# Token boundaries of the two largest roles moved by 32, with a partial output tile that overlaps its neighbour

### What is the reference?

```python
h = rms_norm(x, g_in)
(c_q, c_kv, k_pe, z_mla, q_swa, k_swa, v_swa, z_swa, q_mem, z_mem) = split_cols(h @ w_in, IN_SIZES)
# 8 heads, low-rank queries and keys; a query sees all keys of its own and earlier 64-token chunks
y_mla = mla_attention(c_q, c_kv, k_pe, g_q, g_kv, w_uq, w_ukv, cos, sin) * silu(z_mla)
y_swa = swa_attention(q_swa, k_swa, v_swa, sinks, rel_table) * silu(z_swa)   # the last 128 tokens, 8 heads
y_mem = memory_attention(q_mem, rms_norm(mem, g_mem), w_mem_kv) * silu(z_mem)   # 256 memory tokens, 4 heads
y = concat([y_mla, y_swa, y_mem]) @ w_out
return rms_norm(x + y, norm_final)
```

### What was edited?

Role 0 gives its last 32 tokens to role 1. The planner's code for units already works with a stretch that begins or ends inside a tile: role 0 still has 11 tiles in units of 4, 4 and 3, of which the last has 352 query columns instead of 384. Role 1 now begins inside tile 10, so it has nine own tiles instead of eight, in three units with 416, 384 and 256 query columns instead of two with 512, and its rest units cover tiles 0 to 9 instead of 0 to 10. In the output projection the last, partial tile of a role is moved back so that it is full: role 0's takes 128 tokens of which 32 are also in the tile before it, and role 1's takes 64 tokens of which 32 are. Only the rows that are new are stored. A tile of 64 tokens uses the two halves of the output partitions for two column blocks at once; both partial tiles are computed third from the end. The spacing of squares for role 1 goes from 1.2 to 2.0 in TUNE.

```diff
--- before.py
+++ after.py
@@ -23,7 +23,7 @@
     0, 512, 768, 832, 1856, 2368, 2496, 2624, 3136, 3648)
 
 
-ROLES = ((0, 1408), (1408, 1024), (2432, 896), (3328, 768))
+ROLES = ((0, 1376), (1376, 1056), (2432, 896), (3328, 768))
 ROLE_OF = (0, 3, 1, 2)
 NMAX = 11
 
@@ -87,7 +87,7 @@
 
 
 
-TUNE = ((14, 0, 1.2, 3, 8, 6, 1.0, 1), (8, 0, 1.2, 3, 8, 6, 1.0, 0), (10, 4, 2.6, 4, 5, 6, 0.3, 0), (8, 10, 2.6, 4, 7, 6, 0.6, 0))
+TUNE = ((14, 0, 1.2, 3, 8, 6, 1.0, 1), (8, 0, 2.0, 3, 8, 6, 1.0, 0), (10, 4, 2.6, 4, 5, 6, 0.3, 0), (8, 10, 2.6, 4, 7, 6, 0.6, 0))
 
 
 class Plan:
@@ -1150,10 +1150,18 @@
         self.load("sp", self.now, ("gfin",), "gfin", ["gfin"], 1, 1.0)
 
     def half_tile(self, k):
-        return k * 128 + 64 == self.NT
+        return self.NT - k * 128 <= 64
+
+    def tile_at(self, k):
+
+
+        r = min(128, self.NT - 128 * k)
+        full = 64 if r <= 64 else 128
+        return 128 * k - (full - r), full, full - r
 
     def units_in(self, k):
-        return [u for u in range(self.no) if self.O0[u] < k * 128 + 128 and k * 128 < self.O0[u] + self.TQ[u]]
+        a, m, _ = self.tile_at(k)
+        return [u for u in range(self.no) if self.O0[u] < a + m and a < self.O0[u] + self.TQ[u]]
 
     def phase3(self):
         gates = ["gA%d" % p for p in range(4)] + ["gS", "gM"]
@@ -1615,19 +1623,20 @@
             t = R.tiles[n]
             for u in R.units_in(t):
                 w.wait_ge("dve", tick["dve"]["yA", 3, u])
-            rows = [M.t["gA%d" % (a // 2)][:, a % 2, :] for a in range(8)]
-            rows += [M.t[g][:, a, :] for g in ("gS", "gM") for a in range(4)]
+            a = R.tile_at(t)[0]
+            rows = [M.t["gA%d" % (x // 2)][:, x % 2, :] for x in range(8)]
+            rows += [M.t[g][:, x, :] for g in ("gS", "gM") for x in range(4)]
             if R.half_tile(t):
                 for h in range(2):
                     w.wait_ge(*landed["wo", c + 2 * h])
                 for kc in range(16):
                     for h in range(2):
-                        i = mm(M.ps(bs[0], 0, 512, 64 * h, 64 * h + 64), rows[kc][:, t * 128:t * 128 + 64],
+                        i = mm(M.ps(bs[0], 0, 512, 64 * h, 64 * h + 64), rows[kc][:, a:a + 64],
                                M.t["wo%d" % (c + 2 * h)][:, kc, :], kc == 0, kc == 15)
             else:
                 w.wait_ge(*landed["wo", c])
                 for kc in range(16):
-                    i = mm(M.ps(bs[0], 0, 512), rows[kc][:, t * 128:t * 128 + 128], M.t["wo%d" % c][:, kc, :], kc == 0, kc == 15)
+                    i = mm(M.ps(bs[0], 0, 512), rows[kc][:, a:a + 128], M.t["wo%d" % c][:, kc, :], kc == 0, kc == 15)
             i.then_inc(S["pe"], 1)
         else:
             assert False, op
@@ -2318,14 +2327,16 @@
             t, x = R.tiles[i], M.t[R.ring("xo", i)]
             w.wait_ge("dve", tick["dve"]["fin", i, j])
             if R.half_tile(t):
-                e.dma_start(out=dr["out"][t * 128:t * 128 + 64, 1024 * j:1024 * j + 1024],
-                            in_=x[64 * j:64 * j + 64, 0:1024]).then_inc(S[landed[op][0]], 16)
+                skip = R.tile_at(t)[2]
+                e.dma_start(out=dr["out"][t * 128:t * 128 + 64 - skip, 1024 * j:1024 * j + 1024],
+                            in_=x[64 * j + skip:64 * j + 64, 0:1024]).then_inc(S[landed[op][0]], 16)
             elif i == len(R.tiles) - 1:
                 e.dma_start(out=dr["out"][t * 128:t * 128 + 128, 512 * j:512 * j + 512],
                             in_=M.t["xl_%d" % j][:, :]).then_inc(S[landed[op][0]], 16)
             else:
-                e.dma_start(out=dr["out"][t * 128:t * 128 + 128, 1024 * j:1024 * j + 1024],
-                            in_=x[:, 1024 * j:1024 * j + 1024]).then_inc(S[landed[op][0]], 16)
+                skip = R.tile_at(t)[2]
+                e.dma_start(out=dr["out"][t * 128:t * 128 + 128 - skip, 1024 * j:1024 * j + 1024],
+                            in_=x[skip:128, 1024 * j:1024 * j + 1024]).then_inc(S[landed[op][0]], 16)
         else:
             assert False, op
 
@@ -2524,7 +2535,9 @@
         csq[:tq.size] = tq.reshape(-1)
         xo = np.zeros((NMAX, 128, D), f32)
         xo.reshape(128 * NMAX, D)[:n] = xb[own_tok]
-        if n % 128:
+        if n % 128 > 64:
+            xo[n // 128] = xb[own_tok[-128:]]
+        elif n % 128:
             xo[n // 128, 0:64] = xb[own_tok[-64:]].reshape(64, 2, D // 2).transpose(1, 0, 2).reshape(64, D)
         in_maps.append({
             "xu": xu, "xm": xm, "idn": np.eye(128, dtype=f32), "xo": xo, "csk": csk, "csq": csq,
```

### Where does the old version spend its time?

How to read it: one execution, slowest core, us unless ns; L and a number is a source line. 1 busy time by engine, 2 the same in 40 slices (tenths; PEclk the granted TensorE clock), 3 DMA queues, 4 the chain that set the end, 5 groups by cost and what they waited for, 6 DMA issues and landing times.

```text
span 711.8 us, 10333 instructions; the slowest of 8 cores (678.4 to 711.8 us)
## 1 busy us (share of the span) xinstructions
PE 658.4 (92%) x3505; PEld 317.0 (45%) x3562; DVE 389.7 (55%) x648; ACT 348.3 (49%) x545; POOL 43.8 (6%) x82
## 2 busy tenths in 40 slices
PE   2699999999999989999999989889889899999995
PEld 0244555443344556454545534444434344444442
DVE  1549733436565754444556577877788343343344
ACT  1346411014466643677855687787885222222221
POOL 2501011100001011101000000000000000000000
PEclk9999999999999999999999999999999999999998
DMA  8999600531314368819210010101589555333413
GB/s 186 230 247 320 117 24 11 120 60 30 59 30 149 60 103 135 199 31 196 43 29 12 1 42 1 41 1 41 119 212 235 145 178 175 121 152 147 174 60 118
DMA packets 18732, 77.52 MB, mean 109 GB/s; under 512 B 3112, under 2 KB 4328, under 8 KB 15088
## 3 DMA queue, kind: packets, MB, share of 16 engines
q0 software_dynamic: 9248, 45.91, 30.8%
q1 hardware_dynamic: 9424, 30.86, 12.6%
HBM read 94.08 MB, written 11.53 MB: 148 GB/s over the span
## 4 chain that ended last, share of the span: by engine, by line
PE 79%; DMA 5%; issue 5%; ACT 5%; DVE 4%; POOL 1%; SPq 0%; POOLq 0%; DVEq 0%; ACTq 0%
PE psd L1345 79%; DMA wq_r<-wti 3%; DMA w_r<-wmk 2%; DVE gA_r L1836 1%; ACT rim_r L1795 1%; ACT pmb_r L1786 1%; ACT rim_r L1647 1%; ACT V_r L1769 1%; DMA qv_r<-qu_r 1%; DVE rim_r L1836 1%; SPq L2297 0%; DVE acc_r L1836 0%; ACT Qn_r L1769 0%; DVE psd L2036 0%; POOL xs_r L2178 0%
## 5 line engine op out<-in xcount | busy, mean ns | idle before, releaser
L1345 PE MATMUL psd<-x_r,w_r 128*128 128x512 bf16 (+1 forms) x1134 | 234.7, 361 | 1.6 <-issue 0.5
L1345 PEld LDWEIGHTS psd<-x_r,w_r 128*128 128x128 bf16 x1152 | 110.8, 98 | 115.4 <-issue 5.8
L1345 PE MATMUL psd<-wo_r,gA_r 128*128 128x512 bf16 x343 | 83.7, 384 | 2.9 <-DVE xo_r L1836 2.5
L1805 ACT ACTIVATE junk_r<-xo_r 128x512 f32<-128x512 f32 x44 | 27.7, 630 | 117.8 <-DVE xo_r L1836 117.8
L1786 ACT ACTIVATE pmb_r<-psd 128x768 bf16<-128x768 f32 (+2 forms) x80 | 66.7, 874 | 7.4 <-PE psd L1345 6.2
L1836 DVE TENSOR_TENSOR xo_r<-psd,xo_r 128x512 f32<-128x512 f32 x44 | 30.3, 689 | 71.8 <-PE psd L1345 71.8
L1345 PE MATMUL psd<-x_r,wkv_r 128*128 128x512 bf16 (+1 forms) x189 | 42.9, 386 | 19.1 <-DVE x_r L1845 15.6
L1345 PEld LDWEIGHTS psd<-wo_r,gA_r 128*128 128x128 bf16 x352 | 34.6, 99 | 44.5 <-issue 4.1
L1719 ACT ACTIVATE ze_r<-z_r 128x512 f32<-128x512 f32 (+1 forms) x48 | 28.3, 589 | 49.4 <-DVE z_r L1836 49.1
L1836 DVE TENSOR_TENSOR z_r<-psd,r_r 128x512 f32<-128x512 f32 (+1 forms) x48 | 30.5, 641 | 26.8 <-PE psd L1345 26.8
L1345 PE MATMUL psd<-wo_r,gS_r 128*128 128x512 bf16 x172 | 44.8, 380 | 0.2
(11 more groups left out here) (147 smaller groups left out, 813.7 us busy)
## 6 DMA issues: line engine op xcount, KB each, us to landing
w_r<-wti POOLq DMA_DIRECT2D x24, 512.0 KB, 8.2
xo_r<-xo SPq DMA_DIRECT2D x11, 1024.0 KB, 5.2
out<-xo_r SPq DMA_DIRECT2D x20, 512.0 KB, 2.8
xs_r<-xu POOLq DMA_DIRECT2D x8, 1024.0 KB, 27.4
wo_r<-wo POOLq DMA_DIRECT2D x4, 2048.0 KB, 21.5
w_r<-wmk POOLq DMA_DIRECT2D x8, 512.0 KB, 6.9
xs_r<-xu POOLq DMA_DIRECT2D x4, 768.0 KB, 42.6
wkv_r<-wkv POOLq DMA_DIRECT2D x4, 512.0 KB, 19.7
```

Of the source, the lines that this page charges most:

```text
L1345: return e.matmul(out, lhsT=l, rhs=r, start=s0, stop=s1, skip_group_check=True)
L1805: e.activation(out=M.t[R.ring("junk", n)][:, :], in_=x[:, c * 512:c * 512 + 512], func=AF.Square, accum_out=sv[:, c:c + 1]).then_inc(S["ac ...
```

### What were the times without the change?

| what | us |
|---|---|
| median of three runs (lowest, highest) | 716.43 (713.39, 718.49) |
| the profiled execution, its time | 713.38 |
| its slowest core, core 4: span | 711.8 |
| role 0: cores 0 and 4, spans | 708.6 and 711.8 |
| role 3: cores 1 and 5, spans | 696.8 and 698.0 |
| role 1: cores 2 and 6, spans | 678.4 and 678.7 |
| role 2: cores 3 and 7, spans | 699.8 and 700.5 |
| core 4: TensorE busy, VectorE busy, ScalarE busy | 658.4, 389.7, 348.3 |
| core 2: TensorE busy, VectorE busy, ScalarE busy | 620.1, 374.3, 378.0 |

### What was predicted before the run?

TensorE was taken to bound every role: role 0 711.8 - 10.3 = 701.5 us, role 1 678.4 + 24 = 702. Slowest core about 703.5, 8.3 us less; from the median 716.43 that gives 708.0 us, between 703 and 715.

### Did it help?

New time over old: 0.9929, so faster.

The kernel after takes 710.43 us (median of 12 executions; 716.2 us before, also of 12). The ratio is 0.9929, with a 95% interval of 0.99 to 0.9958: 0.7% faster. The profiled execution took 710.0 us, and its slowest core has a span of 708.5 us.

What follows compares the result with a forecast made beforehand.

Steps and rivals of the forecast that it cites:

- role 1 would end level with role 0: Spans of the two roles after the move: role 0 at 701.5 us, role 1 at 702 us.
- the forecast gain of 8.3 us: Whole kernel: slowest of eight cores at about 703.5 us, 8.3 us less; taken from the median 716.43, giving 708.0 us.
- 10.3 us forecast: Role 0, 32 columns less: projection matmuls 6.1 us, attention 3.0, smaller products about 1.2; output projection stays at 11 tiles.
- 0.219 us for a matmul of 512 columns: TensorE price behind the column terms: 10.74 / 49 = 0.219 us, so 32 columns cost 0.0137 us.
- 24 us forecast: Role 1's total growth on TensorE, from 678.4 us to 702 us.
- the 32 columns (10.3): Role 1's projection, attention and smaller products: it gains the same 10.3 us that role 0 loses.
- half an output tile (7): Role 1's output projection: 64 more matmuls of 64 output partitions, overlapping in pairs, about 7 us.
- one tile that moves from rest to own (1.7): Role 1's tiles: one that becomes an own tile instead of a rest tile costs about 1.7 us.
- perhaps 5 us: Role 1's third unit: 28 more attention steps and 448 more, shorter projection matmuls, perhaps 5 us.
- the two DMA waits of 10 us: Role 1's chain: the third unit could cover them, bringing role 1 under 700 us, or they could grow.
- strongest way to the other side: Role 1's third unit brings new waits, 15 us more than counted; role 1 near 717, time 721 us; slower by over 1%: 0.05.

### Why was the prediction right in its direction and too large in its size?

**The main cause.** The time fell by only 0.7% because the slowest core changed. Role 0 lost 11 to 14 us by its 32 tokens, but role 1 gained 28 to 30 us by the same 32 tokens and became the slowest, at 707.8 us in the mean. With role 0's part alone, and role 1 left as it was, the kernel took 701.87 us (ratio 0.9835); with both it takes 710.43 (ratio 0.9929). The prediction had seen that role 1 would end level with role 0, but at 702 us. Its largest chance, 0.56, was on a gain of over 1%; what came is within 1%, to which it gave 0.39.

**How near the number was, and why.** The prediction put the slowest core at 703.5 us; in the profile it needed 708.5, 5.0 us more. The time itself missed by only 2.4 us (708.0 against 710.43), because the forecast gain of 8.3 us was worked out from the spans of an execution of 713.38 us but taken off the median of 716.43. That this hid half of the miss is luck.

**Role 0: 10.3 us forecast, 11 to 14 measured.** The forecast priced 32 columns less in every projection matmul and every attention step at TensorE's pace. Between the two profiles cores 0 and 4 lost 11.3 and 14.2 us. With every matmul taken at its pitch from start to start (an estimate from the records of core 0 before and core 4 after, which are complete), TensorE's work fell from 632.8 to 622.4 us, by 10.4. The mechanism was right, and its size too; the rest of the fall is less waiting. (The forecast's 0.219 us for a matmul of 512 columns is the length of a group divided by its count, which holds the end of the last one; from start to start it is 0.216, and no term moves by more than 0.2 us.) But the time is not a price per token: with 16 of the 32 tokens moved the work fell by half of that, and role 0 stayed at 713.5 us, since its new plan had an 8.3 us wait for the memory tokens, which neither the plan with 1408 nor the one with 1376 tokens has in that place.

**Role 1: 24 us forecast, 28 to 30 measured, and this set the time.** The forecast was the sum of the 32 columns (10.3), half an output tile (7), one tile that moves from rest to own (1.7) and "perhaps 5 us" for the third unit. The step that failed is the last. Cutting role 1's own tiles into three units instead of two, with no token moved, took its span from 677.7 to 693.3 us: 15.6 us. The prediction named the 448 more, shorter projection matmuls and 28 more attention steps that come with the unit. The matmuls are not what it costs. Two matmuls of 256 columns take 2 x 0.109 us and one of 512 takes 0.216, so the 1044 more matmuls of the projection and attention stages cost about 2.6 us. What the prediction left out are pauses of TensorE. In the change as made, attention became 12.9 us longer, of which 4.9 are matmuls at their pitch and 8.0 are pauses (22.7 us before, 30.7 after); in the projection stage work grew by 10.0 us and pauses shrank by 1.3. So the third unit cost about 9 us here (2.6 and 6.7, an estimate), not 5. The other terms held: they and the 2.6 us add up to 21.6, and TensorE's work grew by 21.4.

**The half tile: 7 us forecast, 7.0 us in the trace.** Pairs of matmuls with 64 output partitions each ran side by side, as the rows of before with such matmuls had suggested. Without that tile role 1 ended 4.7 us earlier, and a new wait of 2.5 us for the output weights accounts for the rest.

**Waits: counted at nothing.** The prediction said that the two DMA waits of 10 us in role 1's chain could be covered or grow, and put no new ones into its sum. Of the two, that for the memory tokens went and that for the rest unit's tokens stayed; the new pauses are in attention, where the forecast had looked for none. The prediction also passed over the number that the change moves beside the tokens, the spacing of squares. At 1.6 instead of 2.0, all else equal, the kernel took 717.4 us: 3 MB of residual tiles and final gain, instead of 1 MB, are then loaded beside the output weights, and TensorE waits 7.1 us for the weights on core 2. So 7 us, more than the whole gain of the change, hang on when two loads of 1 MB start: a residual tile 19 us later, the final gain 43 us earlier. That the plan's placement of buffers sets when they may start is argued from the queue's waits, which end on TensorE's attention work, and was not tried by itself.

**What the slower case was said to be.** The forecast's strongest way to the other side was a third unit with waits that cost 15 us more, at 721 us. Of such pauses the change as made had about 7 us more than before. Its neighbours with 1392 tokens (716.3 us) and with spacing 1.6 (717.4 us) came nearer.

**What stays open.** The price of the third unit depends on how the tiles are cut. With units of 512, 256 and 256 columns and no token moved it was 15.6 us at spacing 1.2, with 4.9 us more of pauses in attention and 10.2 in the projection stage; with spacing 2.0 it was 27 to 28 us in the one run there is, of which 6.8 are the wait for the output weights. For the units of the change itself, 416, 384 and 256, no such run was made, so that their 8.0 us of new pauses in attention come from the third unit and not from the tokens is argued: with 16 tokens fewer and units of 400, 384 and 256 they were 7.4. What ends these pauses was not tried by itself.

### What carries over to other kernels?

Moving work from the longest core to the shortest is worth what the receiver can take at its own price, not at the giver's: here 32 tokens freed 11 to 14 us and cost 28 to 30, because they opened a third unit and a partial tile. Before such a move, count the new instructions and take their price from rows with the same shapes, from start to start and not from the busy time of a group, whose modelled ends hide short pauses. Then price the pauses apart, from a run that makes the new cut and moves no work. And where a planner lays out loads and buffers anew for every parameter, compare neighbours by stage and not by total time: with another spacing of squares the stages before the output phase hardly moved, and weights that shared the DMA engines with three small loads took back the whole gain.

### What was not expected of the hardware?

At spacing 1.6, after TensorE's 7.07 us wait for the output weights, eight matmuls of 512 columns took 3.57 us where the same eight take 1.89 in the undisturbed stream, and the granted clock of the 6 us after the wait (591 to 597) was 0.66, with no idle time: a mixture of the full level, 2.4 GHz, and the lower one, 1.2 GHz. The output phase of that run is 9.2 us longer than in the kernel after (127.2 against 118.0 us), of which the wait itself is 7.1; the rest goes with the lower clock.

Weights that are loaded beside other tiles land later: with 3 MB instead of 1 MB issued beside 8 MB, the slowest landing moved from 45.1 to 52.5 us. The DMA share does not show it. From 540 to 560 us it was 1.01 and 1.02, while 161 and 196 GB/s were moved, so a share of 1.0 does not tell how many bytes pass.
